# A hybrid decoder layer on eight cores: the order of work around and inside the attention stage

**Profile.** How to read it: one execution, slowest core, us unless ns; L and a number is a source line. 1 busy time by engine, 2 the same in 40 slices (tenths; PEclk the granted TensorE clock), 3 DMA queues, 4 the chain that set the end, 5 groups by cost and what they waited for, 6 DMA issues and landing times.

```text
span 3500.7 us, 49328 instructions; the slowest of 8 cores (3373.9 to 3500.7 us)
## 1 busy us (share of the span) xinstructions
PE 2902.6 (83%) x15902; PEld 1506.4 (43%) x15902; DVE 1735.4 (50%) x2627; ACT 1421.1 (41%) x2314; POOL 862.9 (25%) x911
## 2 busy tenths in 40 slices
PE   0599999999999991677775577658979999999959
PEld 0244555555554551444432232214535555555515
DVE  0377777777777773356665243320134343434324
ACT  1476666666666633234433143430033030303151
POOL 1232222222222202143341143320012121212104
PEclk9999999999999995788887787768989999999979
DMA  4943332233332205423200221106635555564417
GB/s 106 191 138 106 117 109 96 95 108 112 116 105 95 72 1 186 79 37 55 49 15 16 53 44 25 25 0 130 134 72 96 93 97 91 97 103 85 72 35 154
DMA packets 97552, 298.31 MB, mean 85 GB/s; under 512 B 12176, under 2 KB 52400, under 8 KB 86224
## 3 DMA queue, kind: packets, MB, share of 16 engines
q0 software_dynamic: 39728, 140.35, 23.5%
q1 hardware_dynamic: 57504, 154.13, 13.5%
HBM read 428.22 MB, written 6.55 MB: 124 GB/s over the span
## 4 chain that ended last, share of the span: by engine, by line
PE 77%; DVE 6%; issue 6%; ACT 5%; DMA 5%; POOL 1%; DVEq 0%; SPq 0%; ACTq 0%; POOLq 0%
PE psum L385 28%; PE psum L1832 14%; PE psum L847 6%; PE psum L1880 6%; PE psum L1753 5%; PE psum L1488 5%; PE psum L2006 3%; PE psum L426 2%; DMA arena<-x_tok 2%; PE psum L453 1%; DMA arena<-xT 1%; DMA arena<-w_down 1%; PE psum L1446 1%; PE psum L1555 1%; ACT arena L1564 1%
## 5 line engine op out<-in xcount | busy, mean ns | idle before, releaser
L385 PE MATMUL psum<-arena 128*128 128x495 bf16 (+1 forms) x4800 | 1064.5, 374 | 0.0
L402 DVE SCALAR_TENSOR_TENSOR arena<-psum,arena 128x492 f32<-128x492 f32 (+1 forms) x900 | 655.9, 729 | 200.8 <-ACT arena L394 129.5
L385 PEld LDWEIGHTS psum<-arena 128*128 128x128 bf16 x4800 | 460.6, 98 | 493.0 <-issue 8.9
L310 POOL TENSOR_TENSOR arena<-arena 128x495 bf16<-128x495 f32 (+1 forms) x240 | 291.7, 1237 | 844.7 <-ACT arena L302 844.6
L1832 PE MATMUL psum<-arena 128*128 128x406 bf16 (+1 forms) x2816 | 485.5, 336 | 10.4 <-DVE arena L1809 10.4
L394 ACT ACTIVATE arena<-psum,arena 128x492 f32<-128x492 f32 (+1 forms) x300 | 227.7, 759 | 406.8 <-PE psum L385 406.6
L1832 PEld LDWEIGHTS psum<-arena 128*128 128x128 bf16 x2816 | 276.3, 98 | 219.2 <-issue 13.8
L1855 DVE SCALAR_TENSOR_TENSOR arena<-psum,arena 128x404 f32<-128x404 f32 (+1 forms) x352 | 224.3, 637 | 268.3 <-ACT arena L1840 249.9
L1840 ACT ACTIVATE arena<-psum,arena 128x404 f32<-128x404 f32 (+1 forms) x176 | 121.0, 687 | 525.2 <-PE psum L1832 525.2
L847 PE MATMUL psum<-arena 128*128 128x407 bf16 (+1 forms) x1280 | 264.9, 369 | 6.3 <-DMA arena<-w_xbc 6.3
L1880 PE MATMUL psum<-arena 128*128 128x404 bf16 (+1 forms) x1408 | 244.1, 334 | 7.1 <-DMA arena<-w_down 6.6
(11 more groups left out here) (203 smaller groups left out, 2943.9 us busy)
## 6 DMA issues: line engine op xcount, KB each, us to landing
arena<-x_tok SPq DMA_DIRECT2D x68, 1024.0 KB, 6.9
arena<-xT SPq DMA_DIRECT2D x224, 247.5 KB, 2.9
arena<-w_up POOLq DMA_DIRECT2D x88, 512.0 KB, 7.0
arena<-w_xbc POOLq DMA_DIRECT2D x44, 512.0 KB, 7.3
arena<-w_down POOLq DMA_DIRECT2D x64, 352.0 KB, 4.8
arena<-w_out POOLq DMA_DIRECT2D x16, 1024.0 KB, 8.9
arena<-w_z POOLq DMA_DIRECT2D x16, 512.0 KB, 5.3
arena<-w_q POOLq DMA_DIRECT2D x16, 512.0 KB, 5.2
```

Of the source, the lines that this page charges most:

```text
L310: po.h.tensor_tensor(out=xg[ti % 2][:, k, 0:n], in0=xf[q % 2][:, 0:n], in1=rbc[:, 0:n], op=ALU.mult).then_inc(g_xg, 1)
L385: i_ = pe.h.matmul(out=pr_pj[c % 4][:, 0:PW[ti] + 3], lhsT=Wp[:, s, k, :], rhs=xg[ti % 2][:, k, 0:PW[ti] + 3], start=k == 0, stop=k == 15)
L402: ve.h.scalar_tensor_tensor(out=acc[c % 3][:, 0:n], in0=pr_pj[c % 4][:, 2 - j:2 - j + n], scalar=cw[:, b, 2 - j:3 - j], in1=acc[c % 3][:, ...
```

**Starting point.**

| | us |
|---|---|
| median of 3 runs | 3508.58 (3505.87 to 3835.26) |
| profiled execution, its own time | 3501.89 |
| span of the profiled execution (core 7, the slowest) | 3500.7 |
| span of core 0, 1, 2, 3 | 3373.9, 3469.8, 3408.3, 3469.8 |
| span of core 4, 5, 6, 7 | 3391.6, 3433.5, 3460.9, 3500.7 |
| TensorE busy on core 7 | 2902.6 (83%) |
| VectorE, ScalarE, GpSimd busy on core 7 | 1735.4, 1421.1, 862.9 |
| chain that ended last, by engine | PE 77%, DVE 6%, issue 6%, ACT 5%, DMA 5% |
| positions for the tables begin to load, core 7 | 1911.28 |
| first unit of attention, core 7 | 1996.75 |
| output projection begins to run, core 7 | 2381.13 |

**Task.**

```python
q, k, v = slices of RMSNorm(h) @ W_in            # 32 query heads, 8 key heads, 64 wide
qh, kh = rmsnorm_per_head(q) * gq, rmsnorm_per_head(k) * gk
qh, kh = rope(qh, first 16 of 64), rope(kh, first 16 of 64)   # cos, sin of position * inv_freq
for each block of 128 queries:
    sc = qh @ [kh of the block before | kh of this block].T / 8     # window of 128
    e  = exp(sc), zero outside the band
    o  = (e @ v) / (e.sum() + exp(sink))
```

**Change tried.** Four things are altered. The constants are loaded once, ahead of the choice of the branch, and the branch is found by a tree of comparisons instead of eight tests in a row. The values are projected in the stage of the tables, whose buffers now lie elsewhere, without the fence between; where the arena has room, `w_v` and the first four `w_k`/`w_q` are loaded by GpSimd's queue at the end of the SSD stage, and the four sines of ScalarE stand among the evictions of the values. In attention the scores of the first half of a block, the average of the block before, and the scores of the second half follow one another, and then come the units. The square of q and k is taken on VectorE instead of GpSimd.

```diff
-    core = nc.partition_id()
-    for v in VARIANTS:
-        with nc.If(core == v):
-            program(nc, sem, arena, psum, dram, PLANS[v])
+    cst = Constants(nc, sem, arena, dram)
+    core = nc.partition_id()
+
+    def branch(lo, hi):
+        if hi - lo == 1:
+            program(nc, sem, arena, psum, dram, cst, PLANS[lo])
+            return
+        mid = (lo + hi) // 2
+        with nc.If(core < mid):
+            branch(lo, mid)
+        with nc.Else():
+            branch(mid, hi)
         nc.end_ifs()
+
+    branch(VARIANTS[0], VARIANTS[-1] + 1)
...
+    WV_EARLY, WA_EARLY = ar.top <= ARENA_BYTES - 16384, ar.top <= ARENA_BYTES - 32768
...
         while nw < len(wloads):
             pool_wx(nw)
             nw += 1
+        if WV_EARLY:
+            pool_vload()
+        if WA_EARLY:
+            pool_afirst()
...
     def act_vproj():
         for i in range(NB):
+            if i == 0:
+                act_table(0)
+            for t in range(1, 4):
+                if i == NB * t // 4:
+                    act_table(t)
             ac.wait_ge(p_v, i + 1)
...
+    def pool_afirst():
+        for w in range(NWA):
+            pool_aload(w)
...
     def act_unit(m, u):
...
-        ac.wait_ge(g_sq, U - 1)
+        ac.wait_ge(v_sq, U - 1)
         ac.wait_ge(g_a, U - 1)
+        if U == 0:
+            ac.wait_ge(v_tab, 6 + 2 * TABN)
...
     def pool_unit(m, u):
...
-        po.wait_ge(p_tl, U - 1)
-        po.h.tensor_tensor(out=sqb_[U % 2][:, 0:w], in0=qb_[U % 2][:, 0:w], in1=qb_[U % 2][:, 0:w], op=ALU.mult).then_inc(g_sq, 1)
...
+    def dve_square(m, u):
+        U = NU * m + u
+        w = unit(u)[2]
+        ve.wait_ge(a_u, U + 1)
+        ve.wait_ge(p_tl, U - 1)
+        ve.h.tensor_tensor(out=sqb_[U % 2][:, 0:w], in0=qb_[U % 2][:, 0:w], in1=qb_[U % 2][:, 0:w], op=ALU.mult).then_inc(v_sq, 1)
...
     def att_events():
 
         ev = [("u", 0, u) for u in range(NU)]
-        for m in range(4):
-            for c in range(NQ):
-                us = [("u", m + 1, u) for u in ucut(c)] if m < 3 else []
-                ev.append(("s", m, c))
-                ev += us
-                ev.append(("o", m, c))
+        for X in range(4 * NQ):
+            m, c = divmod(X, NQ)
+            ev.append(("s", m, c))
+            if X:
+                ev.append(("o",) + divmod(X - 1, NQ))
+            ev.append(("s1", m, c))
+            ev += [("u", m + 1, u) for u in ucut(c)] if m < 3 else []
+        ev.append(("o", 3, NQ - 1))
         return ev
...
     def pool_att():
-        pool_vload()
-        po.wait_ge(p_v, NB)
-        nw = 0
-        while nw < NWA:
-            pool_aload(nw)
-            nw += 1
+        if not WV_EARLY:
+            pool_vload()
+            po.wait_ge(p_v, NB)
+        po.wait_ge(v_tab, 6 + 2 * TABN)
+        if not WA_EARLY:
+            pool_afirst()
+        nw = NWA
...
     def pe_att():
-        pe_vproj()
...
             elif kind == "s":
+                if late and x == 0:
+                    pe_tail(*late)
+                    late = None
+                pe_score(m, x, 0)
                 if late:
                     pe_tail(*late)
                     late = None
-                pe_score(m, x, 0)
+            elif kind == "s1":
                 pe_score(m, x, 1)
...
     def act_att():
-        act_vproj()
...
             elif kind == "s":
+                if late and x == 0:
+                    act_tail(*late)
+                    late = None
+                act_score(m, x, 0)
                 if late:
                     act_tail(*late)
                     late = None
-                act_score(m, x, 0)
+            elif kind == "s1":
                 act_score(m, x, 1)
...
     def dve_att():
         late = None
         for kind, m, x in EV:
             if kind == "u":
+                dve_square(m, x)
                 if late:
                     dve_tail(*late)
                 late = (m, x)
...
-    PE_STAGES = (pe_prefix, pe_norm, pe_ndt, pe_ssd, None, pe_att, pe_oproj, pe_ffn, pe_ple)
-    ACT_STAGES = (act_prefix, act_norm, act_ndt, act_ssd, act_tables, act_att, None, act_ffn, act_ple)
+    PE_STAGES = (pe_prefix, pe_norm, pe_ndt, pe_ssd, pe_vproj, pe_att, pe_oproj, pe_ffn, pe_ple)
+    ACT_STAGES = (act_prefix, act_norm, act_ndt, act_ssd, act_vproj, act_att, None, act_ffn, act_ple)
...
-    FENCE = (0, 2, 3, 4, 5, 6, 7)
+    FENCE = (0, 2, 3, 5, 6, 7)
```

More of the change, by code:

```diff
@@ L120, in alloc, with __init__, program @@
         return v
-def program(nc, sem, arena, psum, dram, pl):
+class Constants:
+    def __init__(self, nc, sem, arena, dram):
+        ar = Arena(arena, ARENA_BYTES)
+        self.ident = ar.alloc([128, 128], BF16)
+        self.identf = ar.alloc([128, 128], F32)
+        self.Tm = ar.alloc([128, 128], BF16)
+        self.Um = ar.alloc([128, 128], BF16)
+        self.ones = ar.alloc([128, 128], BF16)
+        self.onesf = ar.alloc([128, 128], F32)
+        self.sel4 = ar.alloc([128, 32], F32)
+        self.RmT = ar.alloc([128, 128], BF16)
+        self.bdo = ar.alloc([128, 128], BF16)
+        self.rstm = ar.alloc([32, 512], F32)
+        self.vec = ar.alloc([128, 160], F32)
+        self.cw = ar.alloc([128, 24, 4], F32)
+        self.dtb = ar.alloc([32, 1], F32)
+        self.acol = ar.alloc([32, 1], F32)
+        self.es_t = ar.alloc([128, 16], F32)
+        self.top = ar.top
+        s_cst_sp, s_cst_po = sem("consts_sp"), sem("consts_pool")
+        cst, cst32 = dram["cst"], dram["cst32"]
+        for dst, src in ((self.identf[:, :], cst[:, 0:128]), (self.onesf[:, :], cst[:, 384:512]), (self.vec[:, :], dram["vecs"][:, :]),
+                         (self.dtb[:, :], dram["dt_bias"][:, :]), (self.acol[:, :], dram["a_log"][:, :]),
+                         (self.es_t[:, :], dram["sinkv"][:, :]), (self.cw[:, :, :], dram["conv_w"][:, :, :]),
+                         (self.sel4[:, :], cst[:, 768:800]), (self.rstm[:, :], cst32[:, :])):
+            nc.sync.dma_start(out=dst, in_=src).then_inc(s_cst_sp, 16)
+        for dst, c0 in ((self.ident, 0), (self.Tm, 128), (self.Um, 256), (self.ones, 384), (self.RmT, 512), (self.bdo, 640)):
+            nc.gpsimd.dma_start(out=dst[:, :], in_=cst[:, c0:c0 + 128]).then_inc(s_cst_po, 16)
+def program(nc, sem, arena, psum, dram, cst, pl):
     pe, ac, ve, po, sy = Eng(nc.tensor), Eng(nc.scalar), Eng(nc.vector), Eng(nc.gpsimd), Eng(nc.sync)
@@ L145, in stage_end @@
         e.wait_ge(s_bar, 5 * n)
[L147 to L161, removed]
+    ident, identf, Tm, Um, ones, onesf, sel4, RmT, bdo = (
+        cst.ident, cst.identf, cst.Tm, cst.Um, cst.ones, cst.onesf, cst.sel4, cst.RmT, cst.bdo)
+    rstm, vec, cw, dtb, acol, es_t = cst.rstm, cst.vec, cst.cw, cst.dtb, cst.acol, cst.es_t
     cbv = lambda blk: vec[:, V_CB + blk:V_CB + blk + 1]
+    ar.top = cst.top
     BASE = ar.top
@@ L166, in program @@
     a_setup, v_setup = sem("act_setup"), sem("dve_setup")
[L168 to L177, removed]
     def act_setup():
@@ L1321, in program @@
     ATT1 = ar.top
+    s_pos, a_tab, v_tab = sem("pos_loaded"), sem("act_tables"), sem("dve_tables")
+    TABT = ATT1 + ((pl.NQB + 1) * 1024 + 31) // 32 * 32 + (0 if WV_EARLY else 16384)
+    ar.top = TABT
     TW = -(-NK // 2)
@@ L1325, in program @@
     ki = ar.alloc([128, TW], I32)
-    s_pos, a_tab, v_tab = sem("pos_loaded"), sem("act_tables"), sem("dve_tables")
     HALVES = ((0, TW), (TW, NK - TW))
@@ L1332, in sp_tables, with act_table @@
             sy.h.dma_start(out=posi[:, 0:w], in_=dram["pos"][:, o:o + w]).then_inc(s_pos, 16)
[L1334 to L1338, removed]
+    def act_table(i):
+        h, t = divmod(i, 2)
+        o, w = HALVES[h]
+        dst = COSk if t else SINk
+        ac.wait_ge(v_tab, 2 + TABN * h + 12 + 11 * t)
+        ac.h.activation(out=dst[:, o:o + w], in_=rr_[:, 0:w], func=AF.Sin).then_inc(a_tab, 1)
     def dve_tables():
@@ L1409, in program @@
     NWA = 4
-    wa = [ar.alloc([128, 16, 128], BF16) for _ in range(NWA)]
+    wa = [ar.at(ARENA_BYTES - 32768 + 4096 * i, [128, 16, 128], BF16)[0] if WA_EARLY else ar.alloc([128, 16, 128], BF16)
+          for i in range(NWA)]
     UW = max(TT, pl.ktiles[0][1])
@@ L1423, in program @@
     aq = [A0_, A1_]
-    WV_OFF = ar.top
+    assert ar.top <= ARENA_BYTES - 32768 * WA_EARLY - 16384 * (WV_EARLY and not WA_EARLY)
     b_u, b_a, b_b = [bank(0), bank(1)], bank(2), bank(3)
     b_sc, b_o, b_r = [bank(4), bank(5)], bank(6), bank(7)
-    Wv, _e = ar.at(ATT1 + ((NB * 1024 + 31) // 32 * 32), [128, 16, 512], BF16)
+    Wv, _e = ar.at(ARENA_BYTES - 16384 if WV_EARLY else ATT1 + (NB * 1024 + 31) // 32 * 32, [128, 16, 512], BF16)
     s_wv, p_v, a_v = sem("wv_loaded"), sem("pe_v"), sem("act_v")
     s_wa = [sem(f"wa_loaded{i}") for i in range(NWA)]
-    p_u, a_u, g_sq, p_tl, a_ql, a_rq, g_a, v_b, v_ba, v_qk = (
+    p_u, a_u, v_sq, p_tl, a_ql, a_rq, g_a, v_b, v_ba, v_qk = (
         again(p_pj, NI), again(a_acc, NI), again(g_xg, 16 * NTP), again(p_tr, NI), again(a_silu, NI), again(a_bt, 4 * NTP),
```

(18 more changed lines are left out.)

**Predicted.** The slowest core sets the time: core 7, ending at 3500.7 us. Its gains of 24 + 40 + 75 = 139 us lead to about 3370; predicted 3368 us, between 3315 and 3425, with 0.9 for faster by over 2%.

**Effect.** Faster: a run takes 4.5% less time than it did.

| | before | after |
|---|---|---|
| median, us | 3507.22 (4 runs) | 3348.32 (4 runs) |
| median without the slow execution, us | 3505.87 (3 runs) | 3348.32 (4 runs) |
| ratio after/before | | 0.9552, interval 0.9533 to 0.957 |
| profiled execution, its own time | 3501.89 | 3346.13 |
| its span, core 7, the slowest | 3500.7 | 3345.1 |

The kernel is 158 us faster, and core 7 is the slowest both times. The span of core 7 fell by 155.6 us: 26.6 up to the end of the SSD stage, 49.7 from there to the first unit, 74.0 in the rest of attention, 5.3 behind it.

The account below looks back on a forecast made before the run.

Parts of the forecast that it names:

- The start: Branch choice on core 7: three jumps of about 6 us instead of seven with the tree, about 24 us gained.
- The tables: Core 7 before attention's first unit: projection beside 35 us of tables, 85 us shrink to about 45, gain 40 us.
- The blocks: Attention on core 7: new order hides most waits for exponentials, 3 us in 21 blocks, 2 in seven, about 75 us.
- the clock: Units in attention: less idling might raise the low clock (428 ns a matmul), 20 us more on core 7, outside the sum.
- The squares: Attention: 35.2 us move from GpSimd to VectorE, shortening a 25 us wait ahead of tails but loading VectorE; nothing counted.
- The way to the other side: Attention loop: ScalarE becomes the new chain and the loop gains nothing; 64 us remain on core 7, 3445 us; no separate chance.
- cores 1 and 3: Whole spans of the other cores: core 1 gains about 50 + 105 us, ending near 3315; core 3 near 3330.

**Why the total was right and its parts were not all so.**

The time came out at 3348 us where about 3368 was forecast, a gain of 158 us instead of 139. The main cause of the gain is the new order of the blocks: with the old order alone put back, the kernel took 3410.4 us, 62 us more (55 by the ratios of each kernel to the one before). The other parts, each put back alone, were worth 34 us (projection beside the tables), 20 (the tree of comparisons for the branch), 17 (early loads of w_v, w_k and w_q) and 17 (squares on VectorE). In the span of core 7 the three terms of the sum and what lies behind them gave 26.6, 49.7, 74.0 and 5.3 us, where 24, 40, 75 and nothing were forecast.

**The start.** The forecast was that with the tree of comparisons four jumps of about 6 us fall away on core 7, 24 us in all. The first load was issued at 24.2 us instead of 48.1, and with the eight tests in a row again the kernel took 3368.8 us, 20 more (23 by the ratios). Right in mechanism and size. The Trainium skill, page "Runtime: NRT & Kernel Launch", section "Instruction fetch mechanics", says that a taken branch to a target outside the window of prefetched pages has to wait for a fetch. The trace agrees with a wait at every jump, 3.1 to 5.3 us each in the tree and up to 6.6 before, though it does not show the fetch itself.

**The tables.** The values are now projected while the tables are computed, and their weights are loaded early. The forecast made 85 us ahead of the first unit into about 45, a gain of 40, with the projection beside the 35 us of tables and ScalarE's sines holding its last blocks back a little. Measured from the end of the SSD stage: 87.3 us before and 37.6 after, a gain of 49.7. The term was mis-sized by 10 us: what is left is little more than the projection, which became about 5 us longer, 2.3 of them a wait behind a sine and 2.7 a lower clock, and both waits for weights (12.9 and 5.2 us before) are gone. With the early loads off the kernel took 3365.2 us, with the tables ahead of the projection 3382.2.

**The blocks.** This step came out at its number by luck in part. In the new order the average of the block before stands between the two halves of a block's scores, and the projections of the next group's q and k (units) follow right behind. The forecast took 75 us off attention by hidden waits alone, 3 us a block in 21 blocks and 2 in the last seven. Attention lost 74.0 us on core 7: 61.9 in the blocks with units (63 forecast), 9.1 in the last seven (14 forecast), and 3.1 in the first group, ahead of all blocks. In the last seven the chain from one row sum to the next is still score, exponentials, mask, average. Two parts of the chain of waits of the last group show it. Before, two row sums (L1598) 8.20 us apart:

```profile
2320.10 0.70 DVE arena L1598
...
2328.30 0.70 DVE arena L1598
```

After, two row sums (L1633) 6.78 us apart, and between them what a block still waits for:

```profile
2191.68 0.70 DVE arena L1633
...
2193.72 1.07 ACT arena L1599 x2
...
2194.92 1.10 POOL arena L1609
...
2196.37 1.06 PE psum L1620 x4
...
2198.46 0.70 DVE arena L1633
```

But only 42.7 of the 74.0 us are idle time of TensorE. The other 31.4 came from its clock: granted 0.75 of full before and 0.82 after, with a unit's matmul at 428 and 364 ns on average. Two units of the kernel before, from the chain of core 7, show the two levels; the first stands in the first group, where units follow without a wait (granted clock 1.00, 2.4 GHz), the second among the blocks, behind a wait for an exponential (0.57, near the level of 1.2 GHz):

```profile
2006.52 2.73 PE psum L1488 x16
...
2038.80 5.65 PE psum L1488 x16
```

So a wait that is hidden can pay twice, if the clock rises with it. It did in the blocks with units (33.7 us less idle, 28.2 less busy, clock 0.78 to 0.86), and did not in the last group (8.8 us less idle, 0.3 less busy, clock 0.53 and 0.52). With the old order alone back, TensorE's idle time in attention rose by 40.5 us and the busy time of the same matmuls by 19.2. Of the rest of the 31.4 us, 3.3 came back with the squares on GpSimd, and 2.9 are the first group's, whose first two units took 9.37 us before, right behind the wait for w_k, and 6.48 after, so that they go with the projection and the loads and not with the order; some 6 us are not assigned to a part. The forecast had named the clock as 20 us on top and left it out of the sum; hidden waits were over-estimated by about as much as the clock was left out.

**The squares.** This step failed. The forecast counted nothing for them: by its words they shorten a wait of 25 us ahead of the tails (the sum of squares and the rotation), but would add work to VectorE, which already carried the tails. With the squares alone on GpSimd again the kernel took 3365.3 us, 17 more (12 by the ratios, within the spread of the intervals; 11 in the attention of core 7). The gain runs by that wait: in the new order of the blocks, TensorE stood 39.6 us ahead of the sum of squares with the square on GpSimd (880 ns each) and 29.8 with it on VectorE (554 ns).

The cost on the other side was mostly absent. VectorE's busy time in attention stayed at 127.4 us (128.3 before) although it does 22.2 us of squares more: its second and third product of each tail fell from 759 and 1033 ns to 611 and 614. Both the new order and the move of the squares had a share in that. With the squares alone on GpSimd the products took 813 and 757 ns and VectorE was busy for 120.7 us; with the order alone back they took 593 and 883 ns. So the squares cost VectorE 6.7 us where their own time is 22.2. The shorter products themselves saved TensorE nothing that shows: its wait for the third is 13.5 us in the kernel after and 12.4 with the squares on GpSimd. The first product, which reads one operand from PSUM, took 584 to 592 ns in every kernel. The Trainium skill, page "SBUF — State Buffer", section "Who interferes with whom", says that an instruction of VectorE with two SBUF inputs contends with one of GpSimd that reads SBUF, and one with at most one SBUF input outside the two-port modes does not. The trace agrees: in the kernel before, the third product took 0.60 us on average in the 8 cases that began while GpSimd ran nothing, 1.25 in the 17 that began during one of its masks and 1.02 in the 15 that began during its cosine product.

**The way to the other side.** ScalarE as the new chain, with nothing gained in the loop, was the named danger. It did not come: ScalarE is busy 146.0 of 298.6 us, and TensorE's wait for its exponentials is 27.3 us where it was 65.1. Nor did another core take over: cores 1 and 3 gained more (187.4 and 180.4 us in the spans) than core 7, and end earlier than was forecast.

What stays open: the 5.3 us that the stages behind attention gained were not tested, nor were the constants loaded ahead of the branch by themselves, and no kernel separated the clock from the idle time by holding one of them fixed; the split is read from the busy time of equal matmuls.

**What to carry to other kernels.**

Where TensorE idles in short, regular gaps, ask whether a hidden wait will also raise the clock: look at the granted clock of each stretch, and compare the mean of the same matmul there and where TensorE runs dense. A stretch that stays mostly idle, as the last group here, gives back the wait alone. Before moving work between GpSimd and VectorE, look at the means of VectorE's instructions with two SBUF inputs beside one that reads PSUM: a stretched mean says that the move may cost VectorE less than the work's own time. Then look for the wait that the move shortens, since shorter instructions off that path gain nothing. And when one core in a row of tests is last, look at its first fifty microseconds.

**What the runs showed of the hardware that was not expected.**

- Taking 35.2 us of squares off GpSimd cost VectorE far less than the time of the squares: 6.7 us more busy time in the new order (120.7 to 127.4), and 1.2 us less in the old one (129.7 to 128.5).
- GpSimd's own instructions showed no such spread: its cosine product took 1047 to 1062 ns on average in all eight kernels, and its square 880 ns in all three that have it there.
- The square of 404 columns in bf16 on VectorE took 377 ns in the old order of the blocks and 554 in the new one; the instruction is the same in both. It meets the masks of GpSimd, which stand elsewhere in the new order: in the old order all 40 squares began while GpSimd ran nothing (0.37 to 0.40 us), in the new one 26 did (0.37 to 0.40 us), and the 14 that began during an instruction of GpSimd, 13 times a mask, took 0.53 to 0.94 us.
- The same 128 matmuls of the projection took 29.9 us behind a single wait of 20.6 us, and 32.6 us where they began behind a wait of 5.3 us and were broken once by one of 2.3 us (granted clock 0.72 in the 6 us behind it).
